# Plain fp32 FFN products on the raw weights, six weight buffers, wider loads and folds, and an earlier gate row

### What is the reference?

```python
mod = silu(c) @ w_ada + b_ada                       # one row, 6 x 1024
shift1, scale1, gate1, shift2, scale2, gate2 = split(mod, 6)
h = rmsnorm(x, norm1_gain) * (1 + scale1) + shift1
q, k, v, p = split(h @ w_in)                        # widths 512, 128, 128, 512
merged = concat(rmsnorm(window_attention(q, k, v)), rmsnorm(multiscale_pool(p)))
x = x + gate1 * (merged @ w_out)
h2 = rmsnorm(x, norm2_gain) * (1 + scale2) + shift2
x = x + gate2 * ((silu(h2 @ w_gate) * (h2 @ w_up)) @ w_down)
```

### Which lines change?

1. The FFN products are one plain fp32 matmul each, on the raw weights. All the splitting is gone from ScalarE, VectorE and GpSimd.
2. The three FFN buffers of 48 KB become six of 24 KB.
3. `w_ada` and `w_in` are laid out ahead of the run so that each partition reads 8 KB in one piece for each 1 MB load; `w_out` is loaded in four pieces of 1 MB of the same kind. Part 1 of `w_ada` has a second ring, which lies where `w_out` will be.
4. The order of the loads is: parts 0 and 1, `w_in`, `w_out`, parts 2, 3, 4, FFN chunks 0 and 1, part 5 (gate2), FFN chunks 2 to 10.
5. Folds are 128x1024 (the last two of each part stay halves). Parts 2 and 3 are folded behind the softmax, and part 5 behind the first three chunks; the gate2 rows are summed and copied out at chunks 3 and 4.
6. down(j-1) runs behind gate_up(j+1), one chunk later than before; the final product reads PSUM directly.

```diff
@@ SyncE @@
-            for j in range(NB):
-                sp.dma_start(win[:, j], w_in[j]).then_inc(win_in[j], 16)
-                if j % 2 and j // 2 < PIECES:
-                    load_ada(2, j // 2, j // 2 + 1)
+            for j in range(NB // 2):
+                sp.dma_start(win[:, 2 * j:2 * j + 2], w_in[j]).then_inc(win_in[j], 16)
             sp.dma_start(wpl[:, :, :], w_pool).then_inc(pool_in, 16)
+            sp.wait_ge(fold_done, folded(1, KT - 1, NH - 1))
+            for i in (2, 3, 0, 1):
+                sp.dma_start(wo[:, 2 * i:2 * i + 2, :], w_out[:, 2 * i:2 * i + 2, :]).then_inc(wo_in[i], 16)
+            load_ada(2)
             load_ada(3)
-            sp.dma_start(wo[:, KT // 2:, :], w_out[:, KT // 2:, :]).then_inc(wo_pool_in, 16)
-            for n in range(NH):
-                load_ada(4, n, n + 1)
-                sp.dma_start(wo[:, 0:KT // 2, half(n)], w_out[:, 0:KT // 2, half(n)]).then_inc(wo_attn_in[n], 16)
-            load_ada(4, NH)
+            load_ada(4)
...
+            load_gu(0)
+            load_d(0)
+            load_gu(1)
+            load_d(1)
             load_ada(5)
+            for j in range(2, LAST):
+                load_gu(j)
+                load_d(j)
+            load_gu(LAST)
+            load_d(LAST)
@@ VectorE @@
-            folds(2)
-            for h in range(NH):
-                last_folds(2, h)
-
             v_.wait_ge(rsqk_done, 1)
...
-            folds(3, 0, 3)
             v_.wait_ge(bias_done, 1)
... (softmax)
-            folds(3, 3)
+            folds(2)
+            for h in range(NH):
+                last_folds(2, h)
+            folds(3, 0, 2)
+
+            v_.wait_ge(rsm_done, 1)
+            for n in range(NH):
+                ... (x1 = x + gate1 * mixed, needs all of part 2)
+            folds(3, 2)
             for h in range(NH):
                 last_folds(3, h)
...
-                if n == 0:
-                    fold(4, 4, 0)
-                    fold(4, 4, 1)
-            folds(4, 5)
+            folds(4)
...
             for j in range(NCH):
                 gated(j)
+                if j < 3:
+                    folds(5, 2 * j, 2 * j + 2)
+                if j == 2:
+                    for h in range(NH):
+                        last_folds(5, h)
@@ TensorE @@
-                pe.wait_ge(gulo_done, 2 * j + h + 1)
+                pe.wait_ge(gu_in[s][h], 16 * (j // SLOTS + 1))
...
-                    last = mm3(bank(B_GU[j % 3]), h2_hi[:, k, :], h2_lo[:, k, :], gu_hi[s][:, k, :], gu_lo[s][:, k, :],
-                               k == 0, k == KT - 1)
+                    last = pe.matmul(bank(B_GU[j % 3]), h2f[:, k, :], gu_raw[s][:, k, :], start=k == 0, stop=k == KT - 1)
...
             for j in range(NCH):
-                if j + 1 < NCH:
+                if j < LAST:
                     gate_up(j + 1, 0)
                 turn(j)
-                if j + 1 < NCH:
+                if j < LAST:
                     gate_up(j + 1, 1)
-                else:
-                    bias_rows(1)
-                down(j)
-            sum_rows(5, 1)
+                if j in GATE_AT:
+                    n = GATE_AT.index(j)
+                    if n:
+                        pe.wait_ge(half_done, NH + n)
+                    sum_rows(5, 1, n)
+                if j >= 1:
+                    down(j - 1)
+            down(LAST)
@@ layout of the inputs @@
-    win = A(wi.reshape(kt, P, -1, P).transpose(2, 1, 0, 3))
+    win = A(wi.reshape(kt, P, -1, 2, P).transpose(2, 1, 3, 0, 4))
+    ada = np.asarray(w_ada)[0].reshape(kt // 2, 2, P, 6, D).transpose(3, 0, 2, 1, 4)
+    ada = A(ada[list(ADA)])
```

More of the change, by code:

```diff
@@ L86, in build_program @@
     NH = D // HALF
-    NB = w_in.shape[0]
+    NB = 2 * w_in.shape[0]
     QB = 2
@@ L91, in build_program @@
     PIECES = KT // 2
-    SLOTS = 3
+    SLOTS = 6
     E = HALO + P
-    assert D == KT * P and w_in.shape[2] == KT and NB == PB + NP and NH == 2
+    assert D == KT * P and w_in.shape[3] == KT and NB == PB + NP and NH == 2
     rel_dram = nc.dram_tensor("rel_scratch", (NQ, CHUNK, 3 * CHUNK), F32, kind="Internal").ap()
@@ L119, in build_program @@
         SHARED = 24 * KB
[L120 to L128, removed]
+        A_AT, B_AT, C_AT = (BASE + PERM + i * SLOT for i in range(3))
+        RING_AT = BASE + PERM + 3 * SLOT
+        gbc, h2f, silu, act, act_f = row_of(
+            BASE + 8 * KB, SHARED - 8 * KB, ("gbc", [P, D], F32), ("h2f", [P, KT, P], F32), ("silu", [P, FC], F32),
+            ("act", [P, 2, FC], F32), ("act_f", [P, 2, 2, P], F32))
+        aT, yT, sqm, xn2, sq2, aTg = row_of(
             BASE, SHARED, ("aT", [P, QPK, P], F32), ("yT", [P, NP, P], F32), ("sqm", [P, 2, QPK, P], F32),
-            ("xn2", [P, D], F32), ("sq2", [P, D], F32), ("h2f", [P, KT, P], F32), ("aTg", [P, QPK, P], F32))
+            ("xn2", [P, D], F32), ("sq2", [P, D], F32), ("aTg", [P, QPK, P], F32))
         (ident, ones, heads2, col, x_sb, grow, acc,
@@ L144, in build_program @@
         assert RING_AT + PIECES * 2 * D * 4 <= nc.sbuf_usable_end
-        AT = (B_AT, A_AT, C_AT)
+        AT = (B_AT, B_AT + SLOT // 2, A_AT, A_AT + SLOT // 2, C_AT, C_AT + SLOT // 2)
         gu_raw = [place(f"gu_raw{s}", [P, KT, 2 * FC], AT[s]) for s in range(SLOTS)]
[L149 to L153, removed]
+        d_raw = [place(f"d_raw{s}", [P, 2, D], AT[s] + 16 * KB) for s in range(SLOTS)]
         (s_sb, pt, bias, v_sb, k_sb, wpl, invc, pext, win_a, win_b, mix, inv_row, rel_sb, onehot_sb,
@@ L192, in build_program @@
         B_X2T = (0, 2)
-        B_ROWS = ((1, 5), (1, 5))
+        B_ROWS = ((1, 5), (1, 1))
         B_GU, B_AT, B_DOWN = (4, 7, 5), (0, 2), (3, 6)
@@ L198, in build_program @@
             sem(n) for n in ("cols_in", "ident_in", "x_before_in", "inv_in", "table_in", "x_in", "grow_in", "pool_in"))
[L199 to L203, removed]
+        ring_in = [[sem(f"ring{r}_in{i}") for i in range(PIECES)] for r in range(2)]
+        win_in = [sem(f"win_in{j}") for j in range(NB // 2)]
+        wo_in = [sem(f"wo_in{i}") for i in range(KT // 2)]
         gu_in = [[sem(f"gu_in{s}{h}") for h in range(2)] for s in range(SLOTS)]
         d_in = [sem(f"d_in{s}") for s in range(SLOTS)]
+        last_d_in = [sem(f"last_d_in{f}") for f in range(2)]
         out_sem = sem("out_sem")
@@ L211, in build_program @@
             sem(n) for n in ("rel_ps", "rel_done", "rel_out", "bias_in", "bias_done"))
-        fold_done = [sem(f"fold_done{h}") for h in range(NH)]
+        fold_done = sem("fold_done")
         mod_ps, mod_done, half_ps, half_done = (
@@ L227, in build_program @@
             sem(n) for n in ("op_ps", "oa_ps", "x1_done", "ss2_done", "rs2_done", "xn2_done", "x2T_ps"))
[L228 to L233, removed]
+        h2f_done = sem("h2f_done")
+        gu_ps, silu_done, act_done, actT_ps, actT_done, down_ps, last_ps = (
+            sem(n) for n in ("gu_ps", "silu_done", "act_done", "actT_ps", "actT_done", "down_ps", "last_ps"))
+        share_done, base_done, out_done = (sem(n) for n in ("share_done", "base_done", "out_done"))
         dve_chain, pool_chain = sem("dve_chain"), sem("pool_chain")
@@ L237, in half, with folded, ring_of @@
             return slice(n * HALF, (n + 1) * HALF)
+        VF = KT - 2 + 2 * NH
+        def folded(v, k, h=0):
+            return v * VF + (k + 1 if k < KT - 2 else KT - 2 + 2 * h + (k - (KT - 2)) + 1)
+        def ring_of(v):
+            return (ring2, ring_in[1], 16) if v == 1 else (ring, ring_in[0], 16 * max(v, 1))
+        LAST = NCH - 1
+        GATE_AT = (3, 4)
         block = ctx.enter_context(nc.Block())
@@ L242, in _, with load_ada @@
         def _(sp):
[L243 to L253, removed]
-                    for h in range(NH):
-                        if v:
-                            sp.wait_ge(fold_done[h], v * KT)
-                        sp.dma_start(ring[:, i, :, half(h)], rows[:, :, half(h)]).then_inc(tail_in[h], 16)
+            def load_ada(v):
+                buf, landed, _ = ring_of(v)
+                before_it = 0 if v == 2 else v - 1
+                for i in range(PIECES):
+                    if v >= 2:
+                        sp.wait_ge(fold_done, folded(before_it, 2 * i + 1, NH - 1))
+                    sp.dma_start(buf[:, i], w_ada[v, i]).then_inc(landed[i], 16)
             sp.dma_start(col[:, :], cols).then_inc(cols_in, 16)
@@ L263, in _, with load_gu @@
             load_ada(1)
-            for j in range(NB):
-                sp.dma_start(win[:, j], w_in[j]).then_inc(win_in[j], 16)
-                if j % 2 and j // 2 < PIECES:
-                    load_ada(2, j // 2, j // 2 + 1)
+            for j in range(NB // 2):
+                sp.dma_start(win[:, 2 * j:2 * j + 2], w_in[j]).then_inc(win_in[j], 16)
             sp.dma_start(wpl[:, :, :], w_pool).then_inc(pool_in, 16)
+            sp.wait_ge(fold_done, folded(1, KT - 1, NH - 1))
+            for i in (2, 3, 0, 1):
```

(190 more changed lines are left out.)

22 lines of the change are left out of this document (8 added, 14 removed).

### What does the profiler show before the change?

How to read it: one execution, slowest core, us unless ns; L and a number is a source line. 1 busy time by engine, 2 the same in 40 slices (tenths; PEclk the granted TensorE clock), 3 DMA queues, 4 the chain that set the end, 5 groups by cost and what they waited for, 6 DMA issues and landing times.

```text
span 245.6 us, 2744 instructions; the slowest of 8 cores (237.7 to 245.6 us)
## 1 busy us (share of the span) xinstructions
PE 186.7 (76%) x802; PEld 141.8 (58%) x802; DVE 158.6 (65%) x208; ACT 95.1 (39%) x122; POOL 90.9 (37%) x55
## 2 busy tenths in 40 slices
PE   0474205996959889557559999999999999995692
PEld 0043205995959354124557887877877877773270
DVE  1168386832628798286579277577568569569964
ACT  2610000101000770211549669658657667570010
POOL 0100000000080634720460845965874764659100
PEclk9999999999788999967556999999999999999659
DMA  5999999999999999999995759899999999999002
GB/s 128 319 337 241 334 311 323 301 336 312 362 315 327 307 289 332 297 347 332 342 354 231 286 188 391 272 323 352 328 320 344 348 339 339 341 318 305 31 4 85
DMA packets 17707, 71.76 MB, mean 292 GB/s; under 512 B 1594, under 2 KB 2778, under 8 KB 13339
## 3 DMA queue, kind: packets, MB, share of 16 engines
q1 hardware_dynamic: 16352, 70.83, 87.1%
q10 hardware_dynamic: 1340, 0.76, 1.2%
HBM read 70.66 MB, written 0.92 MB: 291 GB/s over the span
## 4 chain that ended last, share of the span: by engine, by line
PE 34%; DMA 33%; DVE 15%; issue 8%; ACT 5%; POOL 2%; SPq 2%; DVEq 0%; ACTq 0%; POOLq 0%
DMA ring<-w_ada 16%; DMA win<-w_in 9%; PE ps L912 8%; DMA wo<-w_out 8%; PE ps L914 7%; PE ps L913 7%; DVE gu_lo L698 6%; ACT gu_hi L422 4%; DVE acc L557 3%; PE ps L897 3%; PE ps L810 3%; PE ps L757 2%; POOL rsqk L475 1%; DVE h2f L684 1%; PE ps L936 1%
## 5 line engine op out<-in xcount | busy, mean ns | idle before, releaser
L557 DVE SCALAR_TENSOR_TENSOR acc<-ring,cact,acc 128x512 f32<-128x512 f32 x84 | 66.8, 845 | 21.6 <-DMA ring<-w_ada 20.4
L528 POOL TENSOR_TENSOR d_lo<-d_raw,d_hi 128x1024 fp32r<-128x1024 f32 x22 | 63.3, 2899 | 38.2 <-ACT d_hi L434 38.2
L698 DVE TENSOR_TENSOR gu_lo<-gu_raw,gu_hi 128x2048 fp32r<-128x2048 f32 x21 | 53.9, 2602 | 14.0 <-ACT gu_hi L422 14.0
L422 ACT ACTIVATE gu_hi<-gu_raw 128x2048 fp32r<-128x2048 f32 x22 | 41.3, 1909 | 4.0 <-DMA gu_raw<-w_gu 4.0
L912 PE MATMUL ps<-gu_hi,h_hi 128*128 128x512 f32 x88 | 37.2, 423 | 4.5 <-DVE h_lo L691 2.6
L914 PE MATMUL ps<-gu_hi,h_lo 128*128 128x512 f32 x88 | 35.5, 403 | 0.0
L913 PE MATMUL ps<-gu_lo,h_hi 128*128 128x512 f32 x88 | 35.4, 403 | 0.0
L749 PE MATMUL ps<-ones,acc 128*128 128x1 f32 x64 | 12.5, 323 | 15.7 <-DVE acc L557 15.7
L912 PEld LDWEIGHTS ps<-gu_hi,h_hi 128*128 128x128 f32 x88 | 17.2, 195 | 10.7 <-issue 7.6
L749 PEld LDWEIGHTS ps<-ones,acc 128*128 128x128 f32 x64 | 12.5, 296 | 16.6 <-issue 16.6
L434 ACT ACTIVATE d_hi<-d_raw 128x2048 fp32r<-128x2048 f32 x11 | 20.9, 1904 | 0.0
(11 more groups left out here) (148 smaller groups left out, 242.9 us busy)
## 6 DMA issues: line engine op xcount, KB each, us to landing
gu_raw<-w_gu SPq DMA_DIRECT2D x22, 1024.0 KB, 13.0
ring<-w_ada SPq DMA_DIRECT2D x18, 1024.0 KB, 16.0
d_raw<-w_d SPq DMA_DIRECT2D x11, 1024.0 KB, 9.4
ring<-w_ada SPq DMA_DIRECT2D x12, 512.0 KB, 17.8
win<-w_in SPq DMA_DIRECT2D x10, 512.0 KB, 18.5
wo<-w_out SPq DMA_DIRECT2D x1, 2048.0 KB, 21.9
wo<-w_out SPq DMA_DIRECT2D x2, 1024.0 KB, 19.2
x_sb<-x SPq DMA_DIRECT2D x1, 512.0 KB, 5.9
```

Source lines behind the costliest of these rows:

```text
L422: a.activation(gu_hi[s][:, ks, :], gu_raw[s][:, ks, :], ACT.Copy).then_inc(guhi_done, 1)
L528: g_.tensor_tensor(d_lo[s][:, f, :], d_raw[s][:, f, :], d_hi[s][:, f, :].bitcast(F32), ALU.subtract).then_inc(dlo_done, 1)
L557: ins = v_.scalar_tensor_tensor(out=a, in0=w, scalar=cact[:, 2, k:k + 1], in1=a, op0=ALU.mult, op1=ALU.add)
L698: v_.tensor_tensor(gu_lo[s][:, ks, :], gu_raw[s][:, ks, :], gu_hi[s][:, ks, :].bitcast(F32), ALU.subtract).then_inc(gulo_done, 1)
```

### What were the times without the change?

| what | value |
|---|---|
| time, median of 3 (range) | 247.15 us (247.09 to 247.45) |
| the profiled execution: span of its slowest core | 245.6 us |
| PE busy | 186.7 us (76%) |
| DVE busy | 158.6 us (65%) |
| ACT busy | 95.1 us (39%) |
| POOL busy | 90.9 us (37%) |
| DMA | 71.76 MB, mean 292 GB/s |
| chain that ended last, by engine | PE 34%, DMA 33%, DVE 15%, issue 8%, ACT 5% |

### What was predicted before the run?

Loads bound the kernel up to the third FFN chunk (132 us plus 3 of start plus stalls, about 139), then TensorE (101 plus 6 plus 4 us): span near 250 us, predicted time 250 us, range 242 to 257.

### Did it help?

Run time went up by 12.9%.

The changed kernel takes 278.88 us (278.07 to 281.19) where the kernel before takes 247.12: 1.129 times as long (95% interval 1.123 to 1.135), 32 us more. All ratios leave out the executions in which some cores showed a lower granted clock and the time was longer (251 to 256 us for the kernel before). In the profiled execution the eight cores have spans from 274.3 to 276.0 us. The page shows the core of 275.4 us; the other views show core 6, with 276.0 us, and core 2 for the kernel before.

The account below looks back on a forecast made before the run.

Parts of the forecast that it names:

- The dearer product: FFN on TensorE: a plain fp32 product takes 0.87 us against 0.69 split; 132 products go from about 91 to about 115 us.
- The splitting was hidden for the most part: FFN on the other engines: the splitting removed was mostly hidden, the FFN taking some 20 us more than its matmuls.
- Two stalls of 2 to 5 us in the queue: Load queue ahead of the FFN: parts 3 and 4 wait for folds of parts 2 and 3, behind the softmax.
- FFN from 113 us, third chunk at 139 us: FFN begins near 113 us; its third chunk, behind 44 MB at 333 GB/s, arrives at about 139 us, stalls included.
- TensorE waits for the third chunk, 12 us: In the FFN, TensorE reaches the third chunk near 127 us and waits for its load, there at about 139 us.
- From the third chunk to the end: Rest of the FFN and the end: 116 products 101 us, gate rows and transposes 6 us, the end 4 us.
- Faster loads in 8 KB runs, and an earlier start: Loads ahead of the FFN: 333 GB/s in 8 KB runs against 310, so 30 MB take some 7 us less.

### Why the direction was right and the time was wrong

The change makes the kernel 32 us slower through two costs that add up. The parts of `w_ada`, 4 MB each, come through a ring of buffers that VectorE frees when it folds (accumulates) a part, and everything goes through one load queue in order. About 15 us come from that queue running empty: with part 3 of `w_ada` folded ahead of the residual step x1 (x + gate1 * mixed) instead of behind it, and nothing else changed, the kernel falls from 1.129 to 1.069 times the kernel before. About 20 us come from the products: with each plain fp32 product replaced by three bf16 matmuls, which take as long as the three fp32r matmuls did, it falls to 1.050 (its output is then not that of the layer). With both it takes 0.990. The prediction said slower, which held; it said 250 us in a range to 257, and the kernel takes 278.9. Of the 26 us between the span of 250 us that it summed and the 276.0 us in the trace, 24 lie ahead of the arrival of the third of the eleven FFN weight chunks, and 2 behind it.

**The dearer product: right.** The prediction took 0.87 us for a plain fp32 product against 0.69 for a split one. In the changed kernel it is 0.86, and put into the kernel before by itself it costs 15 us (263.2 us, 1.062 times). The Trainium skill, FP8 and Floating Point Precision, TensorE Precision Notes, states that true fp32 takes four passes through the array; the traces agree: 0.86 us is 3.7 times the 0.23 us of one fp32r or bf16 matmul of the shape.

**The splitting was hidden for the most part: right.** The kernel before already had TensorE busy for 19.2 of 20 us in the middle of its FFN, from 170 to 190 us. The other engines lost over 60 us each, and the time did not fall.

**Two stalls of 2 to 5 us in the queue: this is the step that failed.** The wait was named and mis-sized: the DMA engines stood idle for 25 us between 76 and 134 us. Two such stalls are 4 to 10 us, and the sum had room for only 4 of them (132 + 3 + 4 = 139 us for the third chunk). The size was taken from the speed of a fold (1.3 us, which is what it measured); that VectorE would also stand in the x1 step, between the folds, was put at nothing, and no reason was given for it. The smaller part of the idle time, 10 us to 98 us, is the softmax: part 3 could not be loaded before part 2 was folded, and that began at 81 us, not 75. No run takes this part away. The larger part, 15 us, is what the prediction did not follow: VectorE works in program order, two tiles of part 3 are ahead of the x1 step and six behind it, and x1 itself had to wait for the gate1 rows (made from part 2), which TensorE sums behind 14 us of `w_out` products (86.3 to 100.6 us), then for ScalarE's copy and four passes of GpSimd (until 111.4). So VectorE held the folds of six tiles back for 15.8 us, 12 of them idle, the ring was not freed, and SyncE's queue, which works in order, held back all FFN loads too. With these folds ahead of x1 the idle time from 98 us on is gone, and the kernel takes 265.6 us, which is still above the predicted range.

**FFN from 113 us, third chunk at 139 us: missed as a result.** They came at 134.1 and 163.4 us. Of the 24 us at the third chunk, 21 are the idle time of the queue beyond the 4 us in the sum. The other 3 lie in a slow first stretch (252 GB/s up to 20 us) and a load rate of 327 GB/s, not 333, from 20 to 76 us; no run isolates them. Moving the folds of part 3 brought the FFN to 127.5 us and the third chunk to 150.1 us. The FFN could not begin near 113 us even then: x1 was done at 112.5, and the folds of part 4 and the gate and norm work come behind it.

**TensorE waits for the third chunk, 12 us: the wait is right, its size is luck.** It measured 12.3 us, but TensorE came to that chunk at 151 us and not at 127, and the chunk came 24 us late as well. It was tempting to blame the gate2 load in front of that chunk. With it three chunks later only some 5 of the 32 us came back (1.110 times the kernel before), since TensorE (10.5 us a chunk) caught up with the queue (9.4 us a chunk) again at the sixth chunk and waited 8.95 us there.

**From the third chunk to the end: right.** The sum was 111 us (101 for 116 products, 6 for gate rows and transposes, 4 for the end); the trace has 112.6. About 2 us of this is clock, which the sum left out: after the 12.3 us in which TensorE waited, the granted clock was 0.50 from 163.3 to 167.0 us, the lower of its two levels (1.2 GHz, not 2.4), and the first four products took 5.49 us instead of 3.44. The Trainium skill, TensorE: Matmul & The Clock Gate, section What's actually happening, says that the gate follows how busy TensorE has been; the trace agrees, with 0.50 granted in the thin stretch from 115 to 134 us and 1.00 from 170 us on. The time of the profiled execution was 2.7 us above its span, where the prediction allowed 1.5.

**Faster loads in 8 KB runs, and an earlier start: smaller than assumed.** The stretch from 20 to 70 us moved 318 GB/s before and 326 after, 2.5% for packets under 8 KB falling from 13,339 to 3,467; the prediction took 310 and 333. It set some 21 us of gain against the 24 us of the dearer products. With the folds of part 3 moved and the products made as cheap as the split ones, the rest of the change gave 1%, 2 to 3 us, and the FFN began at 126.2 us, where the kernel before begins it at 127.3.

### What carries over to other kernels?

An engine that frees the buffers of the load queue must not stand in front of a step that waits for others. In its program put the folds that free buffers first and the waiting step behind them, as long as the folds end before that step's inputs come: here this moved the end of the step by 0.3 us and gave 15 us. When a transfer that comes late looks like the cause, count the idle time of the queue ahead of it first; if the loads and the consumer have nearly the same pace, reordering the loads behind the hole mostly moves the wait (here 5 of 32 us came back). And work taken off engines that were never last is worth nothing if the engine that is last pays for it: price the new product per instruction from the trace (0.86 for 0.69 us) before counting the work that goes away.

### What did the runs show of the hardware beyond that?

- All eight cores ran plain fp32 products nearly back to back (TensorE busy for at least 99.7 of the 100 us from 170 to 270 us) at a granted clock of 1.00. So did the short bf16 products on all eight cores from 170 to 250 us.
- A small transfer on ScalarE's queue took longer where SyncE had issued much ahead of it. The write of the attention bias to scratch memory and the wait for it lasted from 11.4 to at most 30.5 us before, where SyncE had issued some 7 MB of loads by 21 us. They lasted from 12.8 to 43.0 us after, where it does not wait for folds of part 0 and had issued 13 loads of 1 MB by 19 us. That the depth of the queue is the cause is not shown; no run changes it alone. The bias then landed at 62.8 us, and VectorE waited 19 us for it, on the chain that ended last:

```profile
62.88 0.39 DVE L600 COPY bias<-bias 128x128 f32<-128x128 f32 x1 [18.95 <-DMA bias<-rel_scratch]
```

But on this core it cost 1.4 us at most. The next instruction of VectorE, at 63.95 us, also needs a row that GpSimd had ready only at 62.6 us. A long wait on the chain is worth only its lead over the second that ends.
